# Stores of bias rows and of the memory's keys and values issued by ScalarE instead of SyncE, with the sine tables made between the memory's products

**Profiler page.** The page is one execution under the profiler, slowest core; times in us unless marked ns, Lnnn a source line. Parts: engine busy times, 40 slices in busy tenths (PEclk is TensorE's granted clock), DMA queues, the critical chain, the costliest instruction groups (busy, mean ns, idle before and its releaser), DMA issues. The chain is left out here.

```text
span 3993.0 us, 37325 instructions
## 1 busy us (share of the span) xinstructions
PE 3343.3 (84%) x11224; PEld 1862.6 (47%) x11224; DVE 2477.8 (62%) x6502; ACT 845.0 (21%) x2379; POOL 1716.6 (43%) x1326
## 2 busy tenths in 40 slices
PE   6987998999887777777779789979997777787876
PEld 4775887444332333333358668844443333333332
DVE  3327234767777777777641643277677777778774
ACT  1236231111111111111122632211111111111111
POOL 0334444344444445444524434434444454444442
PEclk8999998999999999999999999989998989988998
DMA  8231223999999999999932223279999999999996
GB/s 205 88 105 40 93 91 120 399 404 415 421 421 421 421 411 421 417 403 421 418 112 91 74 65 95 94 273 406 405 422 421 421 421 412 421 413 413 412 417 288
DMA packets 193793, 1218.91 MB, mean 305 GB/s; under 512 B 20560, under 2 KB 26720, under 8 KB 61664
## 3 DMA queue, kind: packets, MB, share of 16 engines
q0 software_dynamic: 147456, 1073.81, 65.3%
q1 hardware_dynamic: 46176, 143.20, 11.5%
HBM read 1206.71 MB, written 9.44 MB: 305 GB/s over the span
## 5 line engine op out<-in xcount | busy, mean ns | idle before, releaser
L1263 POOL DMA_INDIRECT uv_ring<-uv_tab,idx_all x1024 | 1224.9, 1196 | 1409.5 <-PE psum L1549 1310.7
L1379 DVE CUSTOM_DVE_ANT_0 uv_ring<-uv_ring,x 128x1024 f32<-128x1024 f32 x1024 | 1234.1, 1223 | 585.9 <-DMA uv_ring<-uv_tab,idx_all 585.6
L1548 PE MATMUL psum<-uv_ring,diag 128*128 128x512 f32 x2048 | 1146.1, 643 | 461.1 <-ACT diag L1510 461.0
L1549 PE MATMUL psum<-uv_ring,diag 128*128 128x512 f32 x2048 | 1107.8, 624 | 0.0
L1548 PEld LDWEIGHTS psum<-uv_ring,diag 128*128 128x128 f32 x2048 | 396.1, 203 | 1036.7 <-ACT diag L1510 629.3
L1549 PEld LDWEIGHTS psum<-uv_ring,diag 128*128 128x128 f32 x2048 | 413.8, 202 | 537.8 <-issue 537.8
L1510 ACT ACTIVATE diag<-ident,weight 128x128 f32<-128x128 f32 x1024 | 341.1, 392 | 511.5 <-PE psum L1549 258.2
L1502 ACT ACTIVATE th<-z_in 128x4 f32<-128x4 f32 x256 | 52.2, 204 | 1551.1 <-DVE z_in L1384 1551.1
L547 POOL TENSOR_TENSOR w_lo<-raw_mw,w_hi 128x1024 fp32r<-128x1024 f32 x96 | 229.9, 2395 | 326.4 <-POOLq L546 326.4
L1528 PE MATMUL psum<-xT,wq 128*128 128x512 f32 (+2 forms) x576 | 250.1, 552 | 14.1 <-DMA wq<-w_q 12.6
L547 POOL TENSOR_TENSOR y_lo<-raw_w,y_hi 128x1024 fp32r<-128x1024 f32 x56 | 136.4, 2435 | 244.3 <-POOLq L546 244.3
(11 more groups left out here) (208 smaller groups left out, 3602.0 us busy)
## 6 DMA issues: line engine op xcount, KB each, us to landing
raw_mw<-w_merge SPq DMA_DIRECT2D x96, 512.0 KB, 3.4
raw_w<-w_proj SPq DMA_DIRECT2D x56, 512.0 KB, 3.4
wq<-w_q SPq DMA_DIRECT2D x36, 576.0 KB, 8.1
uv_ring<-uv_tab,idx_all POOLq DMA_INDIRECT x1024, 16.9
wm<-w_mem SPq DMA_DIRECT2D x4, 2048.0 KB, 22.8
bias_rows<-ext_sb SPq DMA_DIRECT2D x1, 5120.0 KB, 56.3
bias_odd<-bias_rows SPq DMA_DIRECT2D x2, 2048.0 KB, 8.8
bias_even<-bias_rows SPq DMA_DIRECT2D x2, 1536.0 KB, 7.4
```

Source lines behind the costliest of these rows:

```text
L1263: nc.gpsimd.indirect_dma_start(ring[:, slot, :], None, uv_rows, bass.IndirectOffsetOnAxis(ap=idx_all[:, unit, k:k + 1], axis=0)).then_inc( ...
L1379: done = mark(nc.vector.tensor_tensor_reduce(u, u, tokens, 1.0, 0.0, ALU.mult, ALU.add, z[:, g % 2, k:k + 1]))
L1548: pe.matmul(acc(tile, 0), d, v[:, 0:512], start=False, stop=last)
L1549: pe.matmul(acc(tile, 1), d, v[:, 512:1024], start=False, stop=last).then_inc(row_free, 1)
```

**Timings so far.**

| what | value |
|---|---|
| median of 3 runs | 3997.25 us (3991.63 to 3998.39) |
| profiled execution, its own time | 3994.9 us |
| its span | 3993.0 us |
| TensorE busy | 3343.3 us (84% of the span) |
| VectorE busy | 2477.8 us (62%) |
| GpSimd busy | 1716.6 us (43%) |
| ScalarE busy | 845.0 us (21%) |
| mean granted clock | 0.943 |

**Task.**

```python
def hybrid_layer(x, mem, positions, ...):
    qa, ka, va, qb, kb, vb, qm, gate_pre = jnp.split(x @ w_in, offsets, axis=-1)
    qa = rope(qa.reshape(b, s, A_Q_HEADS, HEAD_DIM), positions)
    ka = rope(ka.reshape(b, s, A_KV_HEADS, HEAD_DIM), positions)
    ya = sliding_window_gqa_sinks(qa, ka, va, sinks)
    yb = chunked_relpos_attention(qb, kb, vb, rel_bias, positions)
    mk, mv = jnp.split(mem @ w_mem_kv, 2, axis=-1)
    ym = memory_cross_attention(qm, mk, mv)
    merged = (gates[:, :, 0] * (ya @ w_br_a) + gates[:, :, 1] * (yb @ w_br_b) + gates[:, :, 2] * (ym @ w_br_m))
    x = layer_norm(ALPHA * x + merged @ w_out, ln1_g, ln1_b)
    x = layer_norm(ALPHA * x + peer_ffn(x, w_query, sub_keys, u_tab, v_tab), ln2_g, ln2_b)
    return x

def reference(x, mem, positions, ...):
    h = layer_norm(x, ln_in_g, ln_in_b)
    for l in range(DEPTH):
        h = hybrid_layer(h, mem, positions, ...)
    return h
```

**Patch.** SyncE issues no stores in the set-up block. ScalarE issues them in its own DMA queue: a layer's keys and values right after the last copy of that layer, and the bias rows after the eighth of its twelve copies. It makes the sine and cosine tables after the tenth copy instead of after the last one.

```diff
-                    for l in range(L):
-                        sp.wait_ge(kv_taken, KV_JOBS * (l + 1))
-                        sp.dma_start(kv_d[l], kv_sb[:, l]).then_inc(kv_stored, 16)
-                        if l == 0:
-                            sp.wait_ge(ext_done, 2)
-                            sp.dma_start(bias_d[0].rearrange("b (r e) -> b r e", r=P),
-                                         ext_sb[:, :].unsqueeze(1).to_broadcast((L * BH, P, EXT))).then_inc(s_ext, 16)
                     sp.wait_ge(s_small, 48)
...
                         act.wait_ge(kv_full, n + 1)
                         nc.scalar.activation(kv_sb[:, l, side, at:at + w], banks[4 + n % 4][:, 0:w],
                                              ACT.Copy).then_inc(kv_taken, 1)
-                    act.wait_ge(reduced, 1)
-                    nc.scalar.activation(sinT[:, :], red[:, 0, :], ACT.Sin)
-                    nc.scalar.activation(cosT[:, :], red[:, 1, :], ACT.Sin)
+                        if i == KV_JOBS - 1:
+                            act.wait_ge(kv_taken, KV_JOBS * (l + 1))
+                            act.dma_start(kv_d[l], kv_sb[:, l]).then_inc(kv_stored, 16)
+                        elif n == KV_JOBS + 1:
+                            act.wait_ge(ext_done, 2)
+                            act.dma_start(bias_d[0].rearrange("b (r e) -> b r e", r=P),
+                                          ext_sb[:, :].unsqueeze(1).to_broadcast((L * BH, P, EXT))).then_inc(s_ext, 16)
+                        elif n == KV_JOBS + 3:
+                            act.wait_ge(reduced, 1)
+                            nc.scalar.activation(sinT[:, :], red[:, 0, :], ACT.Sin)
+                            nc.scalar.activation(cosT[:, :], red[:, 1, :], ACT.Sin)
```

**Estimate beforehand.** TensorE's path in the first 110 us was taken as the bound: the first weight load lands at 81 instead of 101.8 us, moving TensorE forward about 20 us, so 3997 - 20 = 3977 us, range 3969 to 3991 us.

**Effect.** Change in run time: -0.24%.

With the change the kernel takes 3987.96 us (median of 11 runs, 3982.82 to 3991.08) against 3997.25 us before. The ratio is 0.9976, with a 95% interval of 0.9968 to 0.9984, so about 9.3 us less (6.4 to 12.8 us by the interval). The forecast was 3977 us, 20 us less.

The account below looks back on a forecast made before the run.

Parts of the forecast that it names:

- The path and the sign: First 110 us: TensorE idles 26.33 us until the first weight load, queued behind the bias store; moving stores makes the kernel faster (0.82).
- The term that missed: First weight load beside the bias store: issued at 74.07 us, about 7 us to land, so at 81 instead of 101.8 us.
- The taking of turns: DMA engines alternate between two queues: eight pairs of load piece and store row cost about 8 x 0.44 + 3.4 = 7 us.
- The row that misled: Profile row [rows 3]: query weights' loads land in 8.1 us beside the gathers, the basis for expecting alternating queues.
- The sine tables: End of the set-up block: their move gives nothing, since VectorE's last pass at 70.79 us ends the block, not ScalarE.
- ScalarE's issues: DMA issues and a table load on ScalarE hide under the four banks of products.
- Later loads: Projection loads after the first take 7 us instead of 3.4 us until about 104 us, fitting within two units' products.
- The forecast's worst case: Load still waits for the store, which starts some 6 us later: 4003 us; no separate chance given.
- One of its two reasons: Reasons for the 4003 us case: new queue shares its order with SyncE's, or bias packets hold the engines.

**Why the forecast had the direction right and the size wrong.**

**The path and the sign: right.** The forecast said that TensorE's idle time before the projection (26.33 us) ends with the first load of weights, which stood behind the bias store in SyncE's queue. That holds. Once the store had moved to ScalarE's queue, TensorE's first projection product started at 98.01 us instead of 106.14 us. These 8.1 us are the main part of the measured 9.3 us (the rest is within the interval), and they are still apart in layer 1, where the first load is issued 7.97 us sooner. In a kernel that issued the bias store only behind the first two units, TensorE started at 82.00 us, 24.1 us sooner: its idle time fell from 26.33 to 3.25 us. The store was the cause of the long idle time, and the change took a third of it away.

**The term that missed: how soon the load starts beside the store.** The forecast let the load take turns with the store from its arrival, 8 pieces against 8 rows for each engine, about 7 us, so that it would land at 81 us. The taking of turns is real: from first piece to last it took 4.3 us, while 9.9 rows of the store passed on each of the 16 DMA engines. The step that failed is the start of the load, which the forecast put at once and gave no term. That time comes before the turns: for 14.5 us after its issue no piece of the load moved, and 36 rows of the store passed on each engine. 14.5 + 4.3 us put the landing near 93 us, and the gain at 8 us instead of 20 us.

**The cause of those 14.5 us, as far as shown.** A new transfer waits until some 90 KB for each DMA engine (82 to 106 KB measured) of what is already in flight has gone through, and the bias store is slow. The wait stayed at 14.5 to 15.0 us when the store ran 5.5 us sooner, when the smaller store behind it was taken away, and when loads met it at other points of its run (3 rows after its start, and near its middle). It was 14.9 us for a store of ScalarE behind pieces of 5 KB in GpSimd's queue, so it is no order between SyncE's and ScalarE's queues. It was 13.6 us behind pieces of half the size, so it is no count of pieces, which would have halved it. It fell to 5.2 us when the same 5 MB were read from 128 partitions, with a row in 0.13 us instead of 0.41 us, so it is no fixed time.

That last kernel, with the store issued behind the first two units, took 3974.8 us, 24 us less than before; the same order with the store read from 16 partitions took 3992.4 us, with two waits of TensorE of 6.77 and 8.51 us. So the slow reading from 16 partitions sets the price. Whether the backlog sits in the DMA engines or in the path behind them, and what sets its size, stays open.

The Trainium skill, SBUF — State Buffer, section "Door 1: The DMA port swizzle", says that partitions 0 to 15 reach 4 of 16 ports, with about 109 GB/s at the most, and 0 to 127 all of them. The trace agrees: the store from 16 partitions moved 100 GB/s, and from 128 partitions its 5.2 MB took 16.6 us, about 316 GB/s.

**The row that misled.** The forecast took loads that land in 8.1 us beside the gathers, against 3.4 us, as a sign of even sharing. The trace of the kernel before holds the wait in this very place: the first piece of such a load moved 3.8 us after its issue (median of 26 loads), when 92 KB of the gathers had passed on each engine, and its last piece 3.9 us later. Beside the gathers the engines move up to 421 GB/s, 26 KB a microsecond for each of 16; at the store's 100 GB/s, 6.2 KB a microsecond, the same 90 KB are 14.5 us. The row showed the wait at another speed, and I read it as its absence.

The Trainium skill, DMA: Bandwidth & Descriptors, section "Issuing engines are not separate DMA queues", says that transfers of all issuing engines interleave on the same 16 DMA engines and that a second issuer only saves the issue time. Here the interleaving is seen from 88.5 us on, when the load's first piece moved, but the second queue saved 8.1 us of waiting, since the load no longer stood behind all of the store; the measurement decides.

**The rest of the sum.** The sine tables were to give nothing. The set-up block ended with VectorE's pass at 70.75 us (70.79 us before), and the first load was issued at 73.99 us (74.07 us before). ScalarE's issues of 0.36, 0.75 and 0.33 us hid under TensorE's products as forecast. Later loads were to take 7 us and not to starve TensorE, and they did not starve it. But the third, issued at 97.77 us, moved its first piece only 7.3 us later, behind the last 11 rows of the bias store and most of the second store of keys and values (87 KB for each engine). That this was short enough was luck of the place, as little of the bias store was left: with the store issued behind the first units, each load that came after a pause waited 14.5 to 14.7 us, and TensorE ran dry twice.

**The other side.** The forecast's worst case, a load that still waits for the whole store and 4003 us, did not come. One of its two reasons, that the store's packets hold the engines, was part of the truth: they held the load for 14.5 us, and not to the store's end. With the store issued by GpSimd the load did wait for all of it, because no engine left the set-up block before it had landed, and the kernel took 4015.8 us. With the store cut into half rows ScalarE's issues blocked for 8.45 and 13.35 us, the load was issued 12 us late, and the kernel took 3997.4 us.

**What to carry to other kernels.**

Moving a store to another queue takes a load out from behind it, but the load still waits for what the DMA engines have of the store at hand; divide some 90 KB for each engine (70 to 106 KB here) by the rate at which the engine moves that store, and add it to the sum. A store that is read from few partitions makes that wait long, so look at its GB/s in the stretch first: spreading its source over 128 partitions, and issuing it behind the first loads, gave 24 us here where the queue alone gave 9 us. When a row shows two queues side by side, ask at which rate the engines ran in it.

**What the runs showed of the hardware.**

- A transfer's first piece moved 13.6 to 15.0 us after its issue beside a store of 100 GB/s, 5.2 us beside one of about 316 GB/s, and 3.8 us (median) beside the gathers. With nothing else in flight it was 1.3 us. At 100 GB/s it was the same with the store in ScalarE's queue and the load in SyncE's (14.5 us) as with the store in GpSimd's queue and the other transfer in ScalarE's (14.9 us).
- The issue itself can block the engine that makes it: SyncE's second load took 4.6 us to issue beside the bias store, in its own queue and in ScalarE's, against 0.81 us for both loads with none in flight. On ScalarE, behind 4096 half rows, one store's issue took 13.35 us.
- A store that GpSimd issued at 58.32 us kept all engines in the block until it landed at 115.4 us, while stores of SyncE and ScalarE were left in flight at its end.
